# Four of fifteen input-projection blocks computed as three split products, with gathers, pooling and cache averages reordered around them

## The diff under test

The `"in"` blocks 3, 4, 5 and 6 are computed as three float32r products. For them ScalarE copies `h` to a rounded high part in `x` (free until it is loaded again), VectorE writes the low part of `h` into chunks 7 to 14 of `big`, and both split the four weight blocks; VectorE does so after the first cache (`h` and two blocks) and inside the second and third. The copies to `ext` go from VectorE to ScalarE. GpSimd issues four gathers ahead of each pooling group in place of six behind it. In the list, `"mean"` 0 to 3 come after `"in"` 2, 4, 6, 8 (before: 1, 3, 5, 7), `"mean"` 4 after `"in"` 9 as before and behind `"cmp"` 3, and the rest stays. `x` is filled with later gathers only once `"in"` 6 is done.

```diff
--- before.py
+++ after.py
@@ -112,9 +112,15 @@
     ACC["s_mix0"] = 0
     for m in range(NIN):
         FIRST.append(("in", m))
-        if m % 2 == 1:
+        if m in (2, 4, 6, 8):
+            FIRST.append(("mean", m // 2 - 1))
+        elif m in (3, 5, 7, 9):
+            FIRST.append(("cmp", m // 2 - 1))
+            if m == 9:
+                FIRST.append(("mean", 4))
+        elif m >= 10 and m % 2:
             FIRST.append(("mean", m // 2))
-        elif m >= 2:
+        elif m >= 10:
             FIRST.append(("cmp", m // 2 - 1))
     FIRST.append(("mean", 7))
     for c in range(4):
@@ -173,7 +179,10 @@
     b for name, (b0, k, _) in WSEG.items() if name[:-1] in PER
     for b in range(b0, b0 + k) if (b - b0) % PER[name[:-1]] < PER[name[:-1]] - 1)}
 
-SPLIT = [b for name, (b0, k, _) in WSEG.items() if name not in ("w_in", "lru") for b in range(b0, b0 + k)]
+IN3 = [3, 4, 5, 6]
+HL = 7
+SPLIT = [WSEG["w_in"][0] + m for m in IN3]
+SPLIT += [b for name, (b0, k, _) in WSEG.items() if name not in ("w_in", "lru") for b in range(b0, b0 + k)]
 NSPLIT = {b: n for n, b in enumerate(SPLIT)}
 
 
@@ -299,7 +308,7 @@
                 sems[name] = ctx.enter_context(nc.semaphore(name))
             return sems[name]
 
-        x = sb("x", [P, KC, T])
+        x, x_r = sb_both("x", [P, KC, T])
         work, work_r = sb_both("work", [P, 2 * KC, T])
         h = work[:, 0:KC, :]
         y = work[:, KC:2 * KC, :]
@@ -584,8 +593,8 @@
                     pool.wait_ge(S("pa_pv"), 32)
                 elif s == NC + XC + 1:
                     pool.wait_ge(S("sub_ready"), 32)
-                elif s >= NC + XC + 2:
-                    pool.wait_ge(S("h_ready"), 8)
+                elif s >= NC + XC:
+                    acc_done(pool, ACC["in", IN3[-1]])
                 if s >= NC + XC and kind not in ("win", "slc"):
                     acc_done(pool, acc_of(f"xq{kind[3]}", 7))
                 dst = place_of(n)
@@ -617,6 +626,9 @@
             k = 0
             at = NC
             for g in range(4):
+                for _ in range(NC):
+                    tile(at)
+                    at += 1
                 pool.wait_ge(S("ext_ready"), g + 1)
                 if g:
                     pool.wait_ge(S("pool_d"), g)
@@ -636,9 +648,6 @@
                 pool.tensor_tensor(src[:, 16:32], src[:, 16:32], C("poolfix")[:, 16 * g:16 * g + 16],
                                    ALU.mult).then_inc(S("win_step"), 1)
                 k += 1
-                for _ in range(6):
-                    tile(at)
-                    at += 1
             for n in range(at, TILE["win", 0, "k", 0]):
                 tile(n)
             for n in range(TILE["win", 0, "k", 0], TILE["mem0", 0, "k", 0]):
@@ -829,11 +838,26 @@
                 act.activation(gpr, ps[:, 4, :].rearrange("p (k n) -> p k n", k=4)[:, :, 0:24],
                                ACT.Sigmoid).then_inc(S("gates_ready"), 1)
 
+            for c in range(8):
+                act.wait_ge(S("h_ready"), c + 1)
+                act.activation(x_r[:, c, :], h[:, c, :], ACT.Copy).then_inc(S("h_hi"), 1)
+            for m in IN3[0:2]:
+                w_hi(WSEG["w_in"][0] + m)
+            act.wait_ge(S("pool_set"), 2)
+            act.wait_ge(S("pool_past"), 16)
+
             for kind, k in FIRST:
                 g = ACC[kind, k]
                 pa, pb = 2 * (g % 4), 2 * (g % 4) + 1
                 if kind == "in":
                     evict(g, halves(big[:, k, :]), accp[g % 4], -SC if Q <= k < Q + 4 else 1.0)
+                    if k in IN3[0:-2]:
+                        w_hi(WSEG["w_in"][0] + k + 2)
+                    if k < 4:
+                        acc_emptied(act, g)
+                        act.activation(ext[:, k, 16:16 + TP], big[:, k, 0:TP], ACT.Copy)
+                        act.activation(sample(ext[:, k, 16 + TP:EXT])[:, :, 15:19],
+                                       sample(big[:, k, TP:T]), ACT.Copy).then_inc(S("ext_ready"), 1)
                     if k == 3:
                         for q in range(4):
                             acc_emptied(act, ACC["in", q])
@@ -1248,8 +1272,6 @@
             lam = par[:, PARAM["lam"]:PARAM["lam"] + 8]
             link(dve.tensor_scalar(spb[:, 32:40], lam, -1.0, None, ALU.mult))
             dve.tensor_tensor(spb[:, 24:32], lam, spb[:, 32:40], ALU.max).then_inc(S("sp_abs"), 1)
-            dve.wait_ge(S("pool_set"), 2)
-            dve.wait_ge(S("pool_past"), 16)
             wsteps = 0
 
             def small_inputs():
@@ -1295,11 +1317,14 @@
                             link(dve.tensor_tensor(scr[:, 0:half], scr[:, 0:half], scr[:, half:2 * half], ALU.add))
                         dve.tensor_tensor(subs[:, n % 8, :], scr[:, 0:P], scr[:, P:2 * P], ALU.add).then_inc(S("sub_ready"), 1)
                         dve.wait_ge(S("sub_ready"), n + 1)
-                if b < 4:
-                    acc_emptied(dve, ACC["in", b])
-                    dve.tensor_copy(ext[:, b, 16:16 + TP], big[:, b, 0:TP])
-                    dve.tensor_copy(sample(ext[:, b, 16 + TP:EXT])[:, :, 15:19],
-                                    sample(big[:, b, TP:T])).then_inc(S("ext_ready"), 1)
+                        if n in (6, 9):
+                            w_lo(WSEG["w_in"][0] + IN3[2 + n // 9])
+                if b == 0:
+                    for c in range(8):
+                        dve.wait_ge(S("h_hi"), c + 1)
+                        dve.tensor_tensor(big_r[:, HL + c, :], h[:, c, :], F(x_r[:, c, :]), ALU.subtract)
+                    for m in IN3[0:2]:
+                        w_lo(WSEG["w_in"][0] + m)
                 if 1 <= b <= 4:
                     g = b - 1
                     wsteps += g + 2
@@ -1880,7 +1905,9 @@
                 acc_free(pe, g)
                 if kind == "pool" and k < 2:
                     pe.wait_ge(S("pc_dve"), k + 1)
-                if kind == "in":
+                if kind == "in" and k in IN3:
+                    last = chunk(g, WSEG["w_in"][0] + k, x_r, big_r[:, HL:HL + KC, :])
+                elif kind == "in":
                     last = plain(g, WSEG["w_in"][0] + k, h, 8, 0, KC, None if k else "h_ready")
                 elif kind == "mean":
```

## The program it belongs to

```python
def even_mixer(h, past, start_pos, w_in, pool_w, pool_scale, w_ck, w_cv, w_out):
    u, q, (kc, vc, ks, vs, kw, vw), gate = split_even(h @ w_in)
    ...
    a_out = pool_mix(u_ext, t, start_pos, pool_w, pool_scale)
    o_cmp, o_slc = nsa_compressed_selected(q, qpos, kc_f, vc_f, ks_f, vs_f, w_ck, w_cv, past is None)
...
def compress_kv(k, v, w_ck, w_cv):
    # mean over 32 rows at stride 16, then a per-head linear map
    ...
        xs = jnp.pad(x.astype(jnp.float32), ...).reshape(b, n_sub, CMP_STRIDE, g, dh).sum(axis=2)
        acc = xs[:, :n_cmp]
        for r in range(1, CMP_RATIO):
            acc = acc + xs[:, r:r + n_cmp]
        return acc / CMP_BLOCK
    kc = jnp.einsum('bngd,gde->bnge', block_means(k), w_ck.astype(jnp.float32))
    vc = jnp.einsum('bngd,gde->bnge', block_means(v), w_cv.astype(jnp.float32))
```

## Where the time went without the edit

| what | value |
|---|---|
| median of 3 runs | 1873.46 us (1871.75 to 1873.68) |
| the profiled execution | 1874.0 us, span 1872.2 us |
| TensorE busy over the span | 1776.2 us (95%) |
| VectorE, ScalarE, GpSimd busy | 927.1, 689.5, 206.3 us |
| 61.3 to 153.9 us: TensorE, VectorE busy of 92.6 us | 92.49, 80.61 us |
| 61.3 to 153.9 us: granted clock, DMA share, GB/s | 0.98, 0.92, 367 |
| 60 to 80 us: granted clock, TensorE busy of 20 us | 0.91, 18.79 us |
| split of one 128x1024 weight block: high part on ScalarE, low part on VectorE | 1045 ns, 1213 ns (means) |
| VectorE line 1318, the first use of the prompt's inputs, starts | 161.36 us, after 11.05 us of waiting for TensorE |

### Profiler output for the unedited kernel

One profiled execution on the slowest core, in us unless ns is written; L12 is line 12 of the kernel. 1 busy time (PEld: TensorE's weight loads), 2 busy tenths in 40 slices (PEclk: granted clock), 3 DMA queues, 4 the chain that ended last, 5 costly groups with the idle time before them and its releaser, 6 DMA issues.

```text
span 1872.2 us, 32095 instructions
## 1 busy us (share of the span) xinstructions
PE 1776.2 (95%) x13607; PEld 1627.4 (87%) x13607; DVE 927.1 (50%) x1354; ACT 689.5 (37%) x1159; POOL 206.3 (11%) x195
## 2 busy tenths in 40 slices
PE   5999988899999999999999998999999999999996
PEld 4786655698969999999999988998869999999996
DVE  5896864448342644444221857646333644444213
ACT  2115754546143522222222337544244322222221
POOL 2541013212011000000000020213101000000000
PEclk9999999999999999999999999899999999999998
DMA  7897038726452122222222122436522222222221
GB/s 254 349 393 303 27 140 352 306 85 203 146 236 68 57 90 81 87 90 90 82 93 86 62 81 102 158 116 223 197 112 76 68 90 88 81 88 87 89 87 68
DMA packets 61736, 256.98 MB, mean 137 GB/s; under 512 B 11280, under 2 KB 11680, under 8 KB 47984
## 3 DMA queue, kind: packets, MB, share of 16 engines
q1 hardware_dynamic: 42528, 141.96, 22.7%
q0 software_dynamic: 14528, 105.18, 14.0%
q10 hardware_dynamic: 4576, 8.34, 1.3%
HBM read 247.12 MB, written 12.68 MB: 139 GB/s over the span
## 4 chain that ended last, share of the span: by engine, by line
PE 85%; DVE 6%; ACT 3%; DMA 3%; issue 1%; POOL 1%; SPq 0%; DVEq 0%; ACTq 0%; POOLq 0%
PE ps L1694 82%; PE ps L2028 2%; PE ps L1941 1%; DVE wring_r L1228 1%; DMA work<-in_memv 1%; ACT whi_r L732 1%; DVE work L1181 1%; DMA mc<-in_cmpv,idx 1%; ACT work L934 1%; DVE x L1186 1%; DMA big<-in_mem 1%; DMA cst<-in_const 1%; DVE mc L1655 1%; DMA mc<-in_slck,idx 0%; DVE rinv L1165 0%
## 5 line engine op out<-in xcount | busy, mean ns | idle before, releaser
L1694 PE MATMUL ps<-work_r,whi_r 128*128 128x272 f32 x4352 | 756.1, 291 | 16.6 <-DVE wring_r L1228 8.6
L1694 PEld LDWEIGHTS ps<-work_r,whi_r 128*128 128x128 f32 x4352 | 628.6, 190 | 28.1 <-issue 12.5
L732 ACT ACTIVATE whi_r<-wring 128x1024 fp32r<-128x1024 f32 (+1 forms) x232 | 242.4, 1045 | 782.7 <-PE ps L1694 781.5
L1694 PE MATMUL ps<-work_r,wring_r 128*128 128x272 f32 x2432 | 509.5, 290 | 0.0
L1228 DVE TENSOR_TENSOR wring_r<-wring,whi_r 128x1024 fp32r<-128x1024 f32 (+1 forms) x232 | 281.2, 1213 | 418.4 <-ACT whi_r L732 418.1
L1694 PEld LDWEIGHTS ps<-work_r,wring_r 128*128 128x128 f32 x2432 | 384.0, 190 | 0.0
L1694 PE MATMUL ps<-mc_r,whi_r 128*128 128x272 f32 x1216 | 247.0, 289 | 0.0
L610 POOL TENSOR_TENSOR sums<-sums 128x544 f32<-128x544 f32 (+1 forms) x60 | 82.5, 1374 | 1090.6 <-ACT sums L686 1089.2
L1694 PE MATMUL ps<-big_r,whi_r 128*128 128x272 f32 (+1 forms) x960 | 194.0, 287 | 0.0
L1694 PEld LDWEIGHTS ps<-mc_r,whi_r 128*128 128x128 f32 x1216 | 189.6, 189 | 0.2
L1694 PEld LDWEIGHTS ps<-big_r,whi_r 128*128 128x128 f32 x960 | 151.5, 190 | 0.6 <-DVE wring_r L1228 0.4
(11 more groups left out here) (321 smaller groups left out, 1958.2 us busy)
## 6 DMA issues: line engine op xcount, KB each, us to landing
wring<-w_ffn SPq DMA_DIRECT2D x88, 512.0 KB, 3.6
wring<-w_down SPq DMA_DIRECT2D x32, 512.0 KB, 3.6
mc<-in_memk POOLq DMA_DIRECT2D x12, 1024.0 KB, 9.2
wring<-w_w_out SPq DMA_DIRECT2D x16, 512.0 KB, 4.2
wring<-w_mk SPq DMA_DIRECT2D x16, 512.0 KB, 3.6
wring<-w_mv SPq DMA_DIRECT2D x16, 512.0 KB, 3.6
wring<-w_xq SPq DMA_DIRECT2D x16, 512.0 KB, 3.7
wring<-w_xo SPq DMA_DIRECT2D x16, 512.0 KB, 3.6
```

The lines of the kernel that those rows point to most:

```text
L732: act.activation(dst, src, ACT.Copy).then_inc(S("w_hi"), 1)
L1694: return pe.matmul(out, lhsT, rhs, start=start, stop=stop, **kw)
```

## Timing with the edit

The edit hardly moved the run time (-0.22%).

The changed kernel took 1869.41 us (median of 11 runs) against 1875.54 us for the kernel before beside it: a ratio of 0.9978, 95% interval 0.9969 to 0.9987. That is 4.1 us (2.4 to 5.8) faster; the two medians alone are 6.1 us apart, but the ratio compares all the runs. The forecast was 8.5 us of 1873.5, a ratio of 0.9955, and lies outside the interval. The median of 1869.41 us itself lies inside the forecast's range of 1860.5 to 1870 us, at its slow end.

The account below looks back on a forecast made before the run. TensorE's input blocks were taken to bound 61.3 to 153.9 us. Savings of 5.4 and 5.2 us, together 10.6, less 2 us of new waiting gave about 8.5 us: 1865 us, range 1860.5 to 1870.

Parts of the forecast that it names:

- What bounds the stage: Between 61.3 and 153.9 us the input blocks on TensorE, busy 92.49 of 92.6 us, were taken to bound the kernel.
- A split block takes 5.99 us in place of 7.34, four save 5.4 us: Input blocks on TensorE: a split block passes every 5.99 us, a plain one takes 7.34; four blocks save 5.4 us.
- The second cache's average behind block 4, with earlier gathers, hides 5.2 us: Mean 1 behind block 4, gathers 4 to 7 earlier: 3.5 us waiting and 1.7 us slow clock are hidden.
- the fifth cache at 103 to 104 us, 1.5 to 3 us of new waiting: Fifth cache, before done at 110.96 us, put at 103 to 104; new TensorE waiting there or at block 6's split.
- 8 us of new work: VectorE: four weight splits at 1.21 us and eight low parts at roughly 0.65, less 2.1 us of ext copies.
- The strongest case against: Gathers no earlier, VectorE's 8 us land on the fifth cache: mean 4 at 119 us, 1880.5 us total; slower given 0.05.
- What is behind 161 us moves up rigidly: Attention behind 161 us, its gathers too, was to move up rigidly with the earlier stage; no separate size given.

## Afterwards

### Why the prediction was wrong: the fifth cache came later, and the wait for it cost more than twice what was priced

The main cause. The changed kernel is 4.1 us faster (ratio 0.9978, 0.9969 to 0.9987) and not the 8.5 us forecast, because TensorE, 9.2 us ahead of the kernel before at input block 9, is held 4.3 us at the average of the fifth cache and then runs the next block at a lower granted clock (0.80 from 102 to 119 us), 2.5 us more. When that average and the next one were asked for one block later, with nothing else changed, both losses went: the stage from input block 2 to input block 14 took 95.06 us in place of 102.36, and the kernel 1863.71 us, 0.9947 of before, against 1868.09 us for the changed kernel in the same comparison.

What bounds the stage: held for the kernel before, and the forecast took it over too simply. TensorE's busy time of 92.49 out of 92.6 us made it the limit, and VectorE, busy 80.61 us, seemed to have room. In the changed kernel VectorE waits for nothing up to the fifth cache, so VectorE is the limit up to there, and the place in the list at which its sums are wanted decides how long TensorE stands.

"A split block takes 5.99 us in place of 7.34, four save 5.4 us": right. Blocks 4 and 5 came 6.9 us apart with a 0.9 us average between them, so a split block took 6.0 us.

"The second cache's average behind block 4, with earlier gathers, hides 5.2 us": the hiding itself happened. VectorE's wait of 7.57 us before that cache was gone, TensorE did not wait at this average, and the lead at block 9 was 9.2 us, where 10.6 was the forecast; the eviction there is 10.1 us earlier, but 0.9 us of that is a map that only moved behind the block. About 1.2 us went to block 6, which waited 1.0 us for the low part of its weights, a place that the forecast had named. In the stage, however, the saving came from the gathers and not from the order. With the order of before put back alone, TensorE stood 5.5 us at the second cache's average instead of at the fifth's, and the stage took 102.1 us against 102.36; with the gathers put back behind the pooling groups it took 106.50 us, 4.1 us more. Moving an average while VectorE is the limit only moved the wait.

The step that failed: "the fifth cache at 103 to 104 us, 1.5 to 3 us of new waiting". It was done at 106.96 us, and what it cost was 4.33 + 2.54 = 6.9 us. Two terms were mis-sized.

- VectorE's time up to there. From 29.4 to 107.0 us it is filled without a wait for any gather: 20 reduced gathers of 2.77 us are 55.4 us; the low parts of `h` (6.3 us, forecast 5.2) and of four weight blocks come to 10.8 us; three pooling differences take 2.1 us; and 9.3 us are what additions take beyond their usual time while GpSimd forms the pooling windows. In the kernel before, additions beside GpSimd were lengthened by 9.0 us as well, so this fills VectorE's time but is not what the forecast missed. Beside the waits for gathers that went, 13.4 us in all, the forecast set 8 us of new work and the traces show 9.0 (10.8 less 1.8 for the copies that moved). 110.96 - 13.4 + 8 would have been 105.6 us, and with the measured 9.0 it is 106.6. The forecast counted one wait, of 7.57 us, gave no sum for its 103 to 104, and was 3 us too early.
- The clock. A wait of TensorE was priced as its own length. Input block 10 took 9.88 us behind the wait, and 7.34 us in the run with the four blocks as plain products, where TensorE did not wait. The kernel before had the same pair, 3.5 us of waiting and 1.7 us of slow clock behind it; the forecast counted it there as a saving and left it out of the price of the new wait.

The long additions are best seen on both engines at once. VectorE's timeline of the changed kernel, then GpSimd's:

```profile
89.37 1.15 DVE L1317 TENSOR_TENSOR sums<-sums 128x512 f32<-128x512 f32 x2
...
92.85 3.14 DVE L1317 TENSOR_TENSOR sums<-sums 128x512 f32<-128x512 f32 x2
...
97.34 2.57 DVE L1314 TENSOR_TENSOR sums<-mc 128x1024 f32<-128x1024 f32 x1
```
```profile
91.83 2.16 POOL L642 TENSOR_TENSOR mc<-work 128x679 f32<-128x679 f32 x1 [0.95 <-DVE mc L1334]
94.07 4.76 POOL L642 TENSOR_TENSOR mc<-mc 128x677 f32<-128x677 f32 x3
```

The two additions of one line take 1.15 us alone and 3.14 us while GpSimd adds. The Trainium skill says in "SBUF — State Buffer", section "Who interferes with whom", that a VectorE instruction with two SBUF inputs contends with a GpSimd instruction that reads SBUF. By that rule, the trace agrees: these additions have two inputs in SBUF, and every one that runs long up to 107 us does so beside GpSimd's additions.

The strongest case against, VectorE's added work landing whole on the fifth cache, ready at 119 us, for a time of 1880.5 us: it did not come, as the gathers did come earlier (VectorE waits for none until 110 us). But it named the right place. With the four blocks as plain products, and so no split work on VectorE, the fifth cache was done at 98.74 us, TensorE waited for no average, and the stage took 99.52 us: 2.8 us less than with the split blocks. The splits put 10.8 us on VectorE to take 5.4 us from TensorE, and in the order as changed that was a loss in this stage. The whole kernel took 1867.32 us without them, ratio 0.9962 (0.9949 to 0.9976), and 1868.09 us with them in the same comparison, ratio 0.9968 (0.9954 to 0.9982): no difference that can be measured.

"What is behind 161 us moves up rigidly": not shown. In one trace the 2.3 us of the stage are 1.7 us at 402 us, 2.2 us from 577 us to 1105 us and nothing at the end, behind a wait of 2.35 us for a memory value of the second cross-attention. In another of the same kernel a lead of 3.1 us at 158 us is 5.0 us at 577 us and 4.7 us at the end. So of the 4 to 6 us that two comparisons of the changed kernel measured, 2.3 us are shown to come from the stage; where the rest arises is not shown.

### What to carry to other kernels

When work moves from the engine that is busy all the time to one that is busy seven eighths of it, add up the second engine's time to the point where its result is next wanted, waits and long instructions beside another engine included, and compare it with the time at which the first one will now arrive. Where a product is wanted in a fixed order, moving the point at which it is wanted may be worth more than the work saved: here a reordered list was worth 7.3 us of the stage (about 4 us of the kernel's time), against 4.5 us of the stage for four blocks of split products. A new wait of TensorE of a few microseconds costs its length and the slow clock behind it, so price it with a pair of rows of the same trace.

### What the runs showed of the hardware

TensorE's granted clock fell behind waits of a few microseconds: it was 0.80 from 102 to 119 us, where TensorE was held 4.3 us (gaps of 1.21 and 2.28 us) and the next block took 2.5 us longer, and 1.00 in the same stretch when the wait was gone. From 60 to 80 us, where one block waited 1.00 us, it stayed at 1.00. A mean of 0.80 is a mixture of the two levels, 1.2 and 2.4 GHz. The Trainium skill, in "TensorE: Matmul & The Clock Gate", section "What's actually happening", has the throttled clock as the default that activity lifts; the traces agree, as every slow block here stands right behind a wait.

A difference of 0.2% in this kernel could not be read from one trace of each. Two executions of the changed program had spans of 1872.3 and 1867.5 us, with the changed stage alike to 0.01 us; the comparison of stages, from one event to another, was far sharper than that of spans.
